# FFN gate and up projections by one level of Strassen's identity, with the sums of weight quarters shared by GpSimd and VectorE

**Profile.** One profiled execution on the slowest core, in us unless ns is written; L12 is line 12 of the kernel. 1 busy time (PEld: TensorE's weight loads), 2 busy tenths in 40 slices (PEclk: granted clock), 3 DMA queues, 4 the chain that ended last, 5 costly groups with the idle time before them and its releaser, 6 DMA issues.

```text
span 3708.7 us, 48561 instructions; the slowest of 8 cores (3699.3 to 3708.7 us)
## 1 busy us (share of the span) xinstructions
PE 3633.5 (98%) x17824; PEld 1679.3 (45%) x18176; DVE 1185.2 (32%) x1833; ACT 964.0 (26%) x2047; POOL 780.6 (21%) x840
## 2 busy tenths in 40 slices
PE   7999999999999999999999999999999999999998
PEld 4443444444444444444454444444444444444443
DVE  4777443432310101012127864442332111110003
ACT  3564433324100000011035643442330000000000
POOL 3333434441100000000023324433410001000001
PEclk9999999999999999999999999999999999999999
DMA  9686346539855655577577664257497877744575
GB/s 162 91 109 87 48 71 97 91 55 214 131 76 71 87 71 75 79 130 148 108 126 111 88 101 74 39 82 108 77 220 109 129 124 120 111 67 81 108 125 157
DMA packets 474506, 385.55 MB, mean 104 GB/s; under 512 B 77184, under 2 KB 425344, under 8 KB 473120
## 3 DMA queue, kind: packets, MB, share of 16 engines
q0 software_dynamic: 354368, 268.58, 53.2%
q1 hardware_dynamic: 119904, 113.84, 12.4%
HBM read 586.78 MB, written 47.38 MB: 171 GB/s over the span
## 4 chain that ended last, share of the span: by engine, by line
PE 90%; DVE 4%; DMA 2%; issue 2%; ACT 1%; POOL 0%; DVEq 0%; SPq 0%; ACTq 0%; POOLq 0%
PE ps L775 71%; PE ps L951 9%; PE psS L951 6%; PE psS L780 1%; DVE a_sel L1207 1%; DVE a_sd L1224 1%; DVE a_sm L1209 1%; DMA a_pc<-a_P 1%; ACT a_P L1019 1%; DMA xn<-x 1%; PE psS L920 1%; PE ps L867 1%; PE psS L914 1%; PE psS L844 0%; DMA hsl<-hd 0%
## 5 line engine op out<-in xcount | busy, mean ns | idle before, releaser
L775 PE MATMUL ps<-X,wsl 128*128 128x512 bf16 x8636 | 1924.9, 380 | 14.9 <-DVE X L1160 3.1
L775 PEld LDWEIGHTS ps<-X,wsl 128*128 128x128 bf16 x8832 | 853.3, 98 | 1044.3 <-issue 41.9
L775 PE MATMUL ps<-wsl,X 128*128 128x512 bf16 (+1 forms) x3261 | 717.3, 373 | 5.1 <-DMA wsl<-w_first 1.4
L775 PEld LDWEIGHTS ps<-wsl,X 128*128 128x128 bf16 x3328 | 322.9, 98 | 351.4 <-issue 3.6
L1340 DVE TENSOR_TENSOR ffT<-ps,silu 128x512 bf16<-128x512 f32 x176 | 121.7, 692 | 1051.4 <-PE ps L775 1051.4
L1108 ACT ACTIVATE silu<-ps 128x512 bf16<-128x512 f32 x176 | 105.2, 597 | 1101.6 <-PE ps L775 1101.6
L951 PE MATMUL ps<-wsl,ffT 128*128 128x512 bf16 x1677 | 376.3, 379 | 3.1 <-DVE ffT L1340 1.0
L951 PEld LDWEIGHTS ps<-wsl,ffT 128*128 128x128 bf16 x1716 | 167.0, 98 | 199.0 <-issue 1.5
L1419 POOL DMA_DIRECT2D wsl<-w_g x44 | 51.3, 1165 | 955.1 <-PE ps L775 954.7
L951 PE MATMUL psS<-wsl,ffT 128*128 128x512 bf16 x1081 | 243.3, 379 | 0.9
L775 PE MATMUL ps<-wsl,mT 128*128 128x512 bf16 x1002 | 222.6, 379 | 1.2
(11 more groups left out here) (184 smaller groups left out, 2469.7 us busy)
## 6 DMA issues: line engine op xcount, KB each, us to landing
wsl<-w_in POOLq DMA_DIRECT2D x36, 2048.0 KB, 20.8
wsl<-w_g POOLq DMA_DIRECT2D x44, 1024.0 KB, 12.2
wsl<-w_u POOLq DMA_DIRECT2D x44, 1024.0 KB, 16.6
wsl<-w_d POOLq DMA_DIRECT2D x16, 1920.0 KB, 15.6
hsl<-hd SPq DMA_DIRECT2D x96, 256.0 KB, 6.4
wsl<-w_in POOLq DMA_DIRECT2D x16, 1024.0 KB, 14.1
hw<-x SPq DMA_DIRECT2D x64, 256.0 KB, 9.6
wsl<-w_out POOLq DMA_DIRECT2D x8, 2048.0 KB, 26.6
```

Of the source, the lines that this page charges most:

```text
L775: ins = pe.matmul(o, lhsT=lhs(k), rhs=rhs(k), start=k == 0, stop=k == n - 1)
```

**Timings so far.**

| what | value |
|---|---|
| median time | 3709.86 us |
| profiled execution: its own time, span of its slowest core | 3710.32 us, 3708.7 us |
| spans of the 8 cores | 3699.3 to 3708.7 us |
| TensorE matmul busy | 3633.5 us, 98%, 17824 recorded |
| TensorE weight loads recorded | 18176 |
| VectorE, ScalarE, GpSimd busy | 1185.2, 964.0, 780.6 us (32%, 26%, 21%) |
| share of the chain that ended last on TensorE | 90% |
| granted TensorE clock | 0.997 to 0.998 on the 8 cores |

**Computes.**

```python
D_MODEL = 2048
SEQ = 2048
FFN_HIDDEN = ((8 * D_MODEL // 3 + 255) // 256) * 256   # 5632
...
        h = h + merged @ w_out[l]

        # ---- channel mixer: SwiGLU ----
        v2 = _rmsnorm(h, norm2_w[l])
        ff = jax.nn.silu(v2 @ w_ffn_gate[l]) * (v2 @ w_ffn_up[l])
        h = h + ff @ w_ffn_down[l]
    return _rmsnorm(h, final_norm_w)
```

**Patch.** A unit is one weight matrix (gate for even u, up for odd u) times 256 hidden columns, for the 1024 tokens of a half. That was 64 matmuls of 128x128 weights by 512 tokens; a half has 44 units. The first two units of a half stay as they were. In the other 42, weights (2048x256) and X (2048x1024) are cut into 2x2 quarters, and seven products of quarters or sums of quarters, of 8 matmuls each, take the place of the 64 matmuls: 56. The five sums of quarters of X are made once in a half by VectorE. The five sums of quarters of the weights are made for each unit, during the unit before: A and D by GpSimd, B, C and E by VectorE, each of 128 partitions by 8x128 elements in bf16. Two products accumulate onto an earlier product's PSUM bank, once that was copied or read; the remaining combination is two copies from PSUM on ScalarE, five additions or subtractions on VectorE and one addition on GpSimd for a unit. Silu and the product into ffT work on 512 tokens by 128 columns as before.

The weights of a unit now come in a load of their own into one of four cells of 8 KB per partition; the other four cells hold the sums during this stage. The down weights come in six pieces of 7 or 8 rows of blocks, where there were three of 14 or 15. In the second half, the final norm of the first half's tokens runs beside this stage in buffers of its own.

The diff, cut to its core:

```diff
+NBIG, NUP, NDN = 30, HC, 4 * len(PIECES)
+NHALF = NBIG + NUP + NDN
+NLOADS = 2 * NHALF
+
+
+def cells_of(i):
+
+    half, n = divmod(i, NHALF)
+    ring = 4 - 4 * half
+    if n < NBIG:
+        c = 2 * ((n + 2 * half) % 4)
+        return c, c + 1
+    if n < NBIG + NUP:
+        return ring + (n - NBIG) % 4,
+    return (ring + n - NBIG - NUP) % CELLS,
+
...
+def banks_of(u):
+
+    return (0, 1, 2, 3) if u % 2 == 0 else (4, 5, 6, 7)
...
     def ffn_up(half):
-        loads = [take(), take()]
-        for n, (j, sub, tb) in enumerate(FF_ORDER):
-            if (j, sub, tb) == (0, 0, 1):
-                drain_par()
-            if (j, sub, tb) == (2, 0, 0) and half == 1:
-                put(("fnw",))
+        sums = range(4 * half, 4 * half + 4)
+        for c in sums:
+            cell_busy[c] = True
+        ig, iu = take(), take()
+
+        def classic(sub, tb):
+            n = 2 * tb + sub
+            bg, pg = bank("m", ("a_ff", ("s", half, n)))
+            put(("fg", half, n, sub, tb, ig, bg, pg))
+            tick()
+            bu, pu = bank("m", ("d_ff", (half, sub, tb)))
+            put(("fu", half, n, sub, tb, iu, bu, pu))
+            if (sub, tb) == (1, 1):
+                done_with(ig, ("p_ff", ("g", half, n)))
+                done_with(iu, ("p_ff", ("u", half, n)))
+            tick()
+
+        classic(0, 0)
+        put(("x_sum", half, "C"))
+        classic(1, 0)
+        drain_par()
+        classic(0, 1)
+        put(("x_sum", half, "A"))
+        put(("x_sum", half, "E"))
+        classic(1, 1)
+        put(("x_sum", half, "B"))
+        for name in "ADEBC":
+            put(("w_sum", half, 2, name))
+        put(("x_sum", half, "D"))
+        i = take()
+        for u in range(2, NUP):
+            if u == 4 and half == 1:
+                put(("fnw", 0))
                 for t in range(NTL):
                     side_q.append(final_first(t))
-            if (sub, tb) == (0, 0) and j >= 2:
-                loads.append(take())
-            bg, pg = bank("m", ("a_ff", ("s", half, n)))
-            put(("fg", half, n, j * 2 + sub, tb, loads[j], bg, pg))
-            tick()
-            bu, pu = bank("m", ("d_ff", (half, j * 2 + sub, tb)))
-            put(("fu", half, n, j * 2 + sub, tb, loads[j], bu, pu))
-            if (sub, tb) == (1, 1):
-                done_with(loads[j], ("p_ff", ("u", half, n)))
-            tick()
+            unit(half, u, i)
+            i = take() if u + 1 < NUP else None
+        free_cells(sums, ("p_ff", ("M", half, NUP - 1, 7)))
+
+    def unit(half, u, i):
+
+        ba, bd, be, bf = banks_of(u)
+        up = u % 2
+        j = u // 2
+        done = {b: hold(b, *keys) for b, keys in (
+            (ba, [("d_ff", ("a", half, u))]),
+            (bd, [("d_ff", ("d", half, u))]),
+            (be, [("d_ff", (half, u, 0)) if up else ("a_ff", ("e", half, u))]),
+            (bf, [("d_ff", ("f", half, u))]))}
+
+        def product(m, b, first):
+            put(("prod", half, u, m, i, b, done[b] if first else (), first))
+            if m % 2:
+                tick()
+
+        def w_sum(name):
+            if u + 1 < NUP:
+                put(("w_sum", half, u + 1, name))
+
+        product(1, ba, True)
+        put(("u_cp", half, u, 1, ba))
+        w_sum("A")
+        product(4, bd, True)
+        put(("u_cp", half, u, 4, bd))
+        w_sum("D")
+        product(5, be, True)
+        put(("u_z", half, u, be))
+        put(("u_y", half, u))
+        w_sum("B")
+        product(2, bd, False)
+        put(("u_d", half, u, bd))
+        product(6, bf, True)
+        put(("u_f", half, u, bf))
+        w_sum("E")
+        w_sum("C")
+        product(3, be, False)
+        put(("u_e", half, u, be))
+        product(7, ba, False)
+        put(("u_a", half, u, ba))
+        done_with(i, ("p_ff", ("M", half, u, 7)))
...
+    xq = {(r, c): X[:, 8 * r:8 * r + 8, 512 * c:512 * c + 512] for r in range(2) for c in range(2)}
+    xs = [dict([(n, alloc("xs", C0 + (32 * h + 8 + 8 * j) * KB, [8, 512], BF16)) for j, n in enumerate("ABC")],
+               D=xq[0, 1], E=xq[1, 0]) for h in range(2)]
+    wx = [[alloc("wx", C0 + 32 * h * KB + 2 * KB * j, [8, 128], BF16) for j in range(4)] for h in range(2)]
...
         for j in range(HC // 2):
-            loads.append([("cols", 0, 256, w_g_v[:, :, j * 256:(j + 1) * 256]),
-                          ("cols", 256, 512, w_u_v[:, :, j * 256:(j + 1) * 256])])
+            for w_ in (w_g_v, w_u_v):
+                loads.append([("flat", 0, KC * 256, w_[:, :, j * 256:(j + 1) * 256])])
...
+            elif kind == "prod":
+                half, u, m, i, b, prev, first = st
+                w, xm = {1: ("A", "A"), 2: ((0, 0), "B"), 3: ("B", (0, 0)), 4: ("C", (1, 1)), 5: ((1, 1), "C"),
+                         6: ("D", "D"), 7: ("E", "E")}[m]
+                loaded(i)
+                if xm in xs[half]:
+                    on.wait_ge(d_xs, (half, xm))
+                if w in ("A", "B", "C", "D", "E"):
+                    on.wait_ge(g_ws if w in ("A", "D") else d_ws, (half, u, w))
+                lhs = (w_extra(half, u, w) if w in ("A", "D", "E") else
+                       w_quarter(i, *{"B": (0, 1), "C": (1, 0)}.get(w, w)))
+                rhs = xs[half][xm] if xm in xs[half] else xq[xm]
+                bank_free(prev)
+                if m == 7:
+                    on.wait_ge(a_ff, ("p", half, u, 1))
+                elif m == 2:
+                    on.wait_ge(a_ff, ("p", half, u, 4))
+                elif m == 3:
+                    on.wait_ge(d_ff, ("z", half, u))
+                for k in range(8):
+                    ins = pe.matmul(ps[b][:, :], lhsT=lhs[:, k, :], rhs=rhs[:, k, :], start=first and k == 0,
+                                    stop=k == 7, skip_group_check=not first)
+                ins.then_inc(*p_ff.up(("M", half, u, m)))
...
+            elif kind == "u_cp":
+                half, u, m, b = st
+                on.wait_ge(p_ff, ("M", half, u, m))
+                if u == 2:
+                    for j in (0, 1):
+                        on.wait_ge(s_h[j], ("x", half, 24 + j))
+                elif u == 3:
+                    on.wait_ge(s_h[2], ("x", half, 26))
+                if m == 1:
+                    if u > 2:
+                        on.wait_ge(g_ff, (half, u - 1))
+                    dst = u_p
+                else:
+                    if u % 2 and u > 3:
+                        on.wait_ge(d_ff, (half, u - 3, 0))
+                    dst = u_z[u % 2]
+                act.copy(out=dst, in_=ps[b][:, :]).then_inc(*a_ff.up(("p", half, u, m)))
+            elif kind in ("u_d", "u_e", "u_a") and st[1] % 2 == 0:
+                half, u, b = st
+                if kind == "u_d":
+                    on.wait_ge(p_ff, ("M", half, u, 2))
+                    on.wait_ge(d_ff, (half, 1, 1) if u == 2 else (half, u - 2, 1))
+                    act.activation(out=silu[0], in_=ps[b][:, :], func=AF.Silu).then_inc(*a_ff.up(("d", half, u)))
+                elif kind == "u_e":
+                    on.wait_ge(d_ff, ("y", half, u))
+                    if u > 2:
+                        on.wait_ge(d_ff, (half, u - 1, 1))
+                    act.activation(out=silu[1], in_=ps[b][:, :], func=AF.Silu).then_inc(*a_ff.up(("e", half, u)))
+                    act.activation(out=silu[2], in_=u_y[u % 2], func=AF.Silu).then_inc(*a_ff.up(("y", half, u)))
+                else:
+                    on.wait_ge(d_ff, ("a", half, u))
+                    if u > 2:
+                        on.wait_ge(d_ff, (half, u - 2, 0))
+                    act.activation(out=silu[3], in_=u_z[u % 2], func=AF.Silu).then_inc(*a_ff.up(("a", half, u)))
...
+            elif kind == "x_sum":
+                half, name = st
+                for t in range(4 if name == "C" else NTL):
+                    on.wait_ge(d_nm, ("x", 2, half, t, 3))
+                on.wait_ge(p_wo, (half, 4 * NTL - 1))
+                if name == "E":
+                    on.wait_ge(p_ff, ("u", half, 1))
+                    on.wait_ge(d_xs, (half, "C"))
+                elif name == "D":
+                    on.wait_ge(p_ff, ("u", half, 3))
+                    on.wait_ge(d_xs, (half, "B"))
+                q0, q1 = {"A": ((0, 0), (1, 1)), "B": ((0, 1), (1, 1)), "C": ((0, 0), (1, 0)), "D": ((0, 1), (0, 0)),
+                          "E": ((1, 0), (1, 1))}[name]
+                tt(out=xs[half][name], in0=xq[q0], in1=xq[q1], op=ALU.subtract if name in "DE" else ALU.add).then_inc(
+                    *d_xs.up((half, name)))
+            elif kind == "w_sum" and st[2] in "BCE":
+                half, u, name = st
+                i = ff_load(half, u)
+                on.wait_ge(l_w[cells_of(i)[0]], (i, 0))
+                if name == "E" and u > 2:
+                    on.wait_ge(p_ff, ("M", half, u - 1, 6))
+                elif name == "B":
+                    on.wait_ge(g_ws, (half, u, "D"))
```

(166 more changed lines are left out.)

95 lines of the change are left out of this document (48 added, 47 removed).

**After the run.** Run time went down by 1.1%.

The changed kernel takes 3662.6 and 3674.1 us where the kernel before takes 3707.2 to 3709.9 us: a ratio of 0.9891, with a 95% interval of 0.9853 to 0.9929. It is faster by 1.1%, not by the 3.5% that was forecast, and above the forecast range of 3562 to 3615 us. Some executions of every kernel here, two of the four of the changed kernel among them (with them its median is 3950.81 us), ran a whole die at a lower clock, whatever the kernel, and all times given are of the others.

What follows compares the result with a forecast made beforehand. TensorE was taken to bound the FFN stage, a matmul every 215.5 ns. From 3709.9 us, 144.8 us of removed matmuls came off and 15 us were added, giving 3580 us, with a range of 3562 to 3615.

Steps and rivals of the forecast that it cites:

- 144.8 us of removed matmuls: FFN gate and up stages: 672 matmuls fewer, all on TensorE's path, at 0.2155 us each.
- edges: 15 us charged for the wait for the last normalized tiles, the five sums of X and some late loads.
- both fit: Per FFN unit, VectorE's added 6.9 us and GpSimd's 6.5 us were to stay under TensorE's 12.07 us.
- The named way to the other side: VectorE and GpSimd hinder each other in SBUF, times double, a unit lasts 14 us against 13.8: 3730 us.
- Late loads, which were feared: Weight loads, issued 36 us ahead and landing in 16.6, called tight only beside the first half's final norm.

**Why the prediction was wrong.**

The forecast was 3580 us, from 144.8 us of removed matmuls less 15 us for edges. The changed kernel took 3662.6 us.

**The removed work was right.** 672 matmuls are gone, and where nothing waits, the rest run at the old rate, 464 in 100 us. With all weight sums on VectorE and the norm of the second half's tokens held back, the kernel took 3586.0 us, 6 us from the forecast. That run's span is 124.2 us under the kernel before, 20.6 us short of 144.8, where 15 us were charged for edges. About 16 of these 20.6 us lie in the two FFN stages, mostly at their starts: TensorE waits 3.9 us in each half for the first weight sums, which VectorE makes behind the sums of activations.

**Where the time went.** The changed kernel's span is 97.2 us above the count of matmuls, and 15 us were charged. Cut by stages, 14.2 us are missing in the first half's FFN stage, all at its start, 53.2 us in the second half's, 26.3 us in the first half's down projection, and 3.5 us elsewhere. If the second half's start cost what the first's did, an estimate, then some 39 us went beside the final norm of the first half's tokens, and the two starts took 28 us: the edges were charged at half of what they cost.

**The main cause: VectorE stands while GpSimd adds.** The step that failed was "both fit": it added up each engine's operations alone, 6.9 us on VectorE and 6.5 on GpSimd of a unit's 12.07, as if they ran beside each other. A VectorE operation with both inputs in SBUF that meets GpSimd's two sums takes up to 5.6 us, and one of the final norm up to 5.9, where 0.69 and 0.74 us are its own price; one that reads PSUM ran inside the same sums in 0.69. The Trainium skill, SBUF — State Buffer, section "Who interferes with whom", states this: a VectorE instruction with two SBUF inputs and a GpSimd instruction that reads SBUF exclude each other, and the one that comes second stands until the first is done. The trace agrees that VectorE stands, 4185 ns in the mean for the last product of a pair of units; but it stood through two of GpSimd's instructions, not one, and its record begins before theirs. With GpSimd's two sums moved to VectorE, and nothing else changed, the same product took 693 ns, TensorE's 25.8 us of waits beside the norm were gone, and the kernel took 3614 us instead of 3663: the second half's FFN stage fell by 43.8 us, the first half's, at its start, by 7.7.

**It needed a second thing to hurt.** In the first half the same collision costs nothing once the stage runs: it falls on the last product of every second unit, VectorE is 0.73 busy, standing included, and TensorE never waits. In the second half the final norm puts 32 more operations of that kind into VectorE's queue. VectorE then stands for about 24 us of 100 instead of 20, and it stands ahead of operations that the unit's chain still needs, where it stood behind them. ScalarE's copy is late, and TensorE waits for a bank: 25.8 us of idle time, and more at a granted clock of 0.95 to 0.97. Neither alone does it: the final norm without GpSimd's sums runs at full rate, and GpSimd's sums without the final norm do too, in the first half and, once the norm is done, in the second.

**The named way to the other side was half right.** It had the two engines hinder each other and their times double evenly, for 14 us a unit and 3730 us in all. GpSimd's sums hardly suffered, 2.15 us against the 1.90 that was charged. VectorE's operations did, but only some, so the unit kept its 12.07 us until more of them came.

**The second cause was not in the sum at all.** The forecast took the down projection for unchanged. But the plan measures delays in steps, and smaller pieces of down weights made steps of 1.7 us out of 3.2. The norm of the second half's tokens, whose transposes come fourteen steps behind the load of x, came 22 us too early, while x itself landed later (37 to 39 us after its issue, behind five weight loads, against 19 to 21). TensorE's in-order queue stood at its transposes: 26.3 us more in that stage. With the delay set to 28 steps instead of 10, and nothing else changed, the stage took 311.7 us again (311.0 before the change) and the kernel 3635 to 3642 us. The term missing was any cost outside the FFN stage. Which of the two weighed more, the shorter steps or the later landing, stays open.

**Late loads, which were feared, did not happen.** They landed in 10.5 us, and no wait of TensorE is put down to one.

**What to carry to other kernels.**

Where GpSimd takes over elementwise work from VectorE, do not only add up two columns of durations: ask which VectorE operations read two SBUF tensors, and price each that may meet GpSimd at GpSimd's whole run. Here VectorE's own price was a third, 0.69 against 2.15 us, and with the work given back to it VectorE was busy for less of the time.

In a plan that counts delays in steps, a change of a step's size changes every delay that was tuned in them, in other stages too. Look for the waits that were hidden by such a delay, above all those in front of an in-order TensorE queue.

**What the runs showed of the hardware.**

Lost TensorE time came twice: as idle time, and as matmuls at the lower clock behind it. The span should have fallen by 144.8 us and fell by 47.6. Of the 97.2 us between, 72.3 are waits of TensorE (115.2 us against 42.9 before); the other 25 go with a mean granted clock of 0.988 where it had been 0.997. So, by this estimate, the waits cost 1.3 times their length.

VectorE did not get in between two GpSimd sums that lie back to back. In a stretch of the second half its operation of the final norm took 5.85 us, through both sums, 4.20 us, and its record even begins 1.1 us before theirs, while GpSimd was issuing a load. The issue of a load is not what holds it: with all sums on VectorE, two of them ran beside an issue of 1.24 us in 1.28 us together. Why the record begins earlier stays open.
